# Selecting the 256th largest score by counting, with gates in four rows and a router in column groups

## The diff under test

From 512 keys up (tiles 3 to 7) the threshold is built bit by bit: after one pass for the sign, 31 counting passes each compare all scores with a candidate, count, and keep or drop one bit; closing passes rank ties and make the mask. Gate weights are multiplied with `w_mq` and `w_mk` once, at the start, so that the gates come directly from `uT` as rows, one partition per head, and scans and exponents work on four partitions. The GLA block product takes two heads at once. The router's eight products go to four column groups of 32, and one product with `fold` adds them up.

```diff
+            def bits_begin(n, K, sc):
+                count, sign2, sign, want = [found[0:n, i:i + 1] for i in range(1, 5)]
+                V.memset(least[0:n], 2.0)
+                step(TS(mark[0:n, 0:K], sc, 0.0, None, ALU.is_ge, ALU.add, accum_out=count))
+                step(TS(sign2, count, float(TOPK_P), 2.0, ALU.is_ge, ALU.mult))
+                TS(sign, sign2, -1.0, None, ALU.add)
+                step(TS(want, sign2, (2 * TOPK_P - K - 1) / 2, float(K - TOPK_P + 1), ALU.mult, ALU.add))
+                step(TS(sc, sc, sign, None, ALU.mult))
+
+            def bits_next(n, K, sc, i):
+                count, accept, want = found[0:n, 1:2], found[0:n, 5:6], found[0:n, 4:5]
+                part, weight = (least_hi[0:n], 1 << (14 - i)) if i < 15 else (least_lo[0:n], 1 << (30 - i))
+                step(TS(mark[0:n, 0:K], sc, least[0:n], None, ALU.is_ge, ALU.add, accum_out=count))
+                step(TS(accept, count, want, float(weight), ALU.is_ge, ALU.mult))
+                if i == 14:
+                    V.memset(least_lo[0:n], 1 << 15)
+                step(STT(out=part, in0=accept, scalar=-max(weight / 2, 1.0), in1=part, op0=ALU.add, op1=ALU.add))
+
+            def bits_end(n, K, sc):
+                count, sign, edge = found[0:n, 1:2], found[0:n, 3:4], found[0:n, 6:7]
+                m = mark[0:n, 0:K]
+                TS(edge, least[0:n], sign, None, ALU.mult)
+                step(TS(sc, sc, sign, None, ALU.mult))
+                step(TS(m, sc, edge, None, ALU.is_gt, ALU.add, accum_out=count))
+                step(TS(m, sc, edge, None, ALU.is_equal))
+                step(V.tensor_tensor_scan(m, m, m, count, ALU.add, ALU.max))
+                step(TS(m, m, float(TOPK_P), None, ALU.is_gt))
+                step(STT(out=m, in0=sc, scalar=edge, in1=m, op0=ALU.is_ge, op1=ALU.is_gt))
+                step(STT(out=sc, in0=sc, scalar=edge, in1=m, op0=ALU.is_gt, op1=ALU.max))
+                step(TS(sc, sc, -1.0, -NEG, ALU.add, ALU.mult))
...
-                        step(V.max(top8[0:n], sc))
-                        step(V.match_replace(sc, top8[0:n], sc, NEG))
+                        if by_bits(t):
+                            bits_next(n, K, sc, i)
+                        else:
+                            step(V.max(top8[0:n], sc))
+                            step(V.match_replace(sc, top8[0:n], sc, NEG))
...
 # TensorE, route
-                            last = mmul(MA[0:n, 0:NE], yT[:, k, 0:n], wr[:, k, :], start=(k == 0), stop=(k == KD - 1))
+                            last = mmul(MA[32 * (k % 4):32 * (k % 4) + 32, 0:n], wr[:, k, :], yT[:, k, 0:n], start=(k < 4), stop=(k >= 4))
...
+                    if s == 1:
+                        pe.wait_ge(S("parts_ready"), t + 1)
+                        mmul(MA[0:n, 128:128 + NE], picked[:, 0:n], fold[:], start=True, stop=True).then_inc(S("route_ps"), 1)
...
 # TensorE, recur
+                        gates_t = RB[0:GR, WC:WC + n]
+                        for h in range(H):
+                            mmul(gates_t, wgu[:, h, :], uT[:, h, 0:n], start=(h == 0), stop=False)
+                        for h in range(H):
+                            last = mmul(gates_t, wgv[:, h, :], mp[0:HC + 1, h, 0:n], start=False, stop=(h == H - 1))
...
-                        for b in range(3 * H):
-                            last = mmul(RB[0:n, 0:8], srcs[b // H][0:HC, b % H, 0:n], wif[:, b, :], start=(b == 0), stop=(b == 3 * H - 1))
...
-                        for h in (0, 2, 1, 3):
-                            b = 64 * (h % 2)
-                            if h == 1:
-                                step(last)
-                            last = mmul(RA[0:n, 128 * h:128 * h + n], qkT[b:b + 64, 2 + h // 2, 0:n], qkT[b:b + 64, h // 2, 0:n], start=True, stop=True)
+                        for p in range(2):
+                            last = mmul(h4(RA, n, n)[:, 2 * p:2 * p + 2], qkT[:, p, 0:n], qkT[:, 2 + 2 * p:4 + 2 * p, 0:n], start=True, stop=True)
...
-                            last = mmul(RB[:, 128 * h:128 * h + n], sm(n, GATES + h).to_broadcast([n, 128]), ident[0:n, 0:n], start=True, stop=True)
...
-                            last = mmul(RB[:, 128 * h:128 * h + n], sm(n, LF + h).to_broadcast([n, 128]), ident[0:n, 0:n], start=True, stop=True)
...
-                            last = mmul(RB[:, 128 * h:128 * h + n], sm(n, LF + h).to_broadcast([n, 128]), upper[0:n, 0:n], start=True, stop=True)
+                            last = mmul(RB[0:HC, 128 * h:128 * h + n], ident[0:H, h:h + 1].to_broadcast([H, HC]), row_w[:, 0:n], start=True, stop=True)
...
+                            arg = RB[0:n, 128 * h:128 * h + n]
+                            pick = ident[0:H, h:h + 1].to_broadcast([H, n])
+                            mmul(arg, pick, row_c[:, 0:n], start=True, stop=False)
+                            last = mmul(arg, row_i[:, 0:n], pick, start=False, stop=True)
...
 # VectorE, recur
+                        step(TT(row_f[:, 0:n], row_f[:, 0:n], row_ln[:, 0:n], ALU.subtract))
+                        V.tensor_tensor_scan(row_m[:, 0:n], row_f[:, 0:n], row_i[:, 0:n], m0[g][:], ALU.add, ALU.max)
+                        step(V.tensor_tensor_scan(row_c[:, 0:n], row_f[:, 0:n], row_f[:, 0:n], 0.0, ALU.add, ALU.min))
...
-                        for h in range(H):
-                            ins = V.tensor_tensor_scan(mm[:, h, 0:n], h4(RB, 128, n)[:, h], mi[:, h, 0:n], m0[g][:, h:h + 1], ALU.add, ALU.max)
```

More of the change, by code:

```diff
@@ L51 @@
 NEG = -1.0e30
+BITS_FROM = 512
+IG = 32
+GR = IG + H
 OUTSIDE = -3.0e38
@@ L79, in selects, with by_bits @@
     return keys(t) > (TOPK_P if t < NPT else TOPK_S)
+def by_bits(t):
+    return t < NPT and keys(t) >= BITS_FROM
 def score_units(t):
@@ L143, in build @@
         ps = [ctx.enter_context(nc.psum_tensor(f"bank_pair{i}", [128, 1024], F32)) for i in range(4)]
-        ones = keep("ones", [128, 128])
+        ones = keep("ones", [128, 1])
         chosen_sum = keep("chosen_sum", [128, NE])
@@ L179 @@
 NWIN = 3
+FOLD_SLOT = 14
 LOGIT_SLOT = [0, 1, 3, 5]
@@ L233, in trunk @@
         wmq, wmk = sb("wmq", [HC, H, HC]), sb("wmk", [HC, H, HC])
-        wif = sb("wif", [HC, 3 * H, 2 * H])
-        bif = sb("bif", [128, 2 * H])
-        wr, br = sb("wr", [128, KD, NE]), sb("br", [128, NE])
+        wgu = sb("wgu", [HC, H, GR])
+        wgv = sb("wgv", [HC + 1, H, GR])
+        wr, br = sb("wr", [128, KD, 32]), sb("br", [128, NE])
+        fold = sb("fold", [128, NE])
         x0 = sb("x0", [128, 2, D])
@@ L295, in trunk @@
         kc = sb("kc", [128, H, HC])
-        mi = sb("mi", [128, H, 128])
-        mm = sb("mm", [128, H, 128])
+        decay = sb("decay", [HC, H])
         mw = sb("mw", [128, H, 128])
@@ L381, in project @@
                         half += 1
+                    if t == 0 and s == 1:
+                        with nc.allow_non_contiguous_dma("small vectors"):
+                            for dst, src in fold_loads:
+                                sp.dma_start(dst, src).then_inc(S("fold_loaded"), 16)
                     if t == 0:
@@ L388, in project @@
                         sp.dma_start(x0_d[128 * t:128 * t + n], x0[0:n, t % 2, :]).then_inc(S(f"x0_stored{t % 2}"), 16)
+                    if s == 16 and t == 0:
+                        sp.wait_ge(S("consts"), 1)
+                        with nc.allow_non_contiguous_dma("small vectors"):
+                            for dst, src in late_loads:
+                                sp.dma_start(dst, src).then_inc(S("vec_loaded"), 16)
                     if s == 8:
@@ L755, in project, with fold_gates @@
                     yield
+            def fold_gates():
+                for s in range(SLOTS_T):
+                    if s == FOLD_SLOT:
+                        act.wait_ge(S("wT_ps"), 1)
+                        copy(qcT[:, :, 0:HC], h4(RA, HC, HC))
+                        A.mul(kcT[:, :, 0:HC], h4(RB, HC, HC), HC ** -0.5).then_inc(S("wT_ready"), 1)
+                    if s == FOLD_SLOT + 1:
+                        act.wait_ge(S("wg_ps"), 1)
+                        folded = RA[0:HC, 0:2 * H * H].rearrange("p (h g) -> p h g", h=H)
+                        for gate0, at in ((H, 0), (0, IG)):
+                            copy(wgu[:, :, at:at + H], folded[:, :, gate0:gate0 + H])
+                            last = copy(wgv[0:HC, :, at:at + H], wif[:, 2 * H:3 * H, gate0:gate0 + H])
+                        last.then_inc(S("wg_ready"), 1)
+                    yield
             def attend(t):
@@ L1142, in recur @@
                     if s == 11:
[L1144 to L1150, removed]
+                        dve.wait_ge(S("arg_ps"), t + 1)
+                        TT(mw[0:n, :, 0:n], h4(RB, n, n), minmask[0:n, 0:n].unsqueeze(1).to_broadcast([n, H, n]), ALU.min).then_inc(S("arg_ready"), 1)
                     if s == 12:
                         dve.wait_ge(S("qk2_ps"), t + 1)
```

(33 more changed lines are left out.)

169 lines of the change are left out of this document (92 added, 77 removed).

## What the kernel has to compute

```python
def _dsa_attend(q, qi, wi, qpos, k, v, ki, topk):            # group A, per block of 128 queries; topk = 256
    admissible = (jnp.arange(S)[None, :] // CHUNK) <= qchunk[:, None]
    rel = jax.nn.relu(jnp.einsum('bthd,bsd->bths', qi, ki) * D_I ** -0.5)
    iscore = jnp.einsum('bth,bths->bts', wi * H_I ** -0.5, rel)
    iscore = jnp.where(admissible[None], iscore, -jnp.inf)
    _, sel = lax.top_k(iscore, topk)                          # then softmax attention over the chosen keys
...
def mlstm_chunk(q, k, v, ig, lf, C0, n0, m0):                 # group C; group B (gla_chunk) is alike, with decays per channel
    Fc = jnp.cumsum(lf, axis=1)
    a = Fc + m0[:, None]
    Dm = jnp.where(causal, Fc[:, :, None] - Fc[:, None, :] + ig[:, None, :], -jnp.inf)
    m = jnp.maximum(a, jnp.max(Dm, axis=2))
    w_in = jnp.exp(Dm - m[:, :, None])
    w_st = jnp.exp(a - m)
    qk = jnp.einsum('btd,bsd->bts', q, k) * w_in              # per head
    num = qk @ v + w_st[..., None] * (q @ C0)
    ...
    qc, kc = u @ w_mq, (u @ w_mk) * HD_C ** -0.5              # u: silu of a causal convolution
    gates = concat([qc, kc, vc]) @ w_if + b_if                # ig = gates[:4], lf = log_sigmoid(gates[4:])
    y = concat([ya, yb, yc]) @ w_out
    x = layer_norm(ALPHA * x + y)
...
    s = jax.nn.sigmoid(x @ w_router)                          # 16 experts; two per token, within the best group of four
```

## Where the time went without the edit

| | before |
|---|---|
| median of 3 runs | 1380.88 us (1375.57 to 1395.33) |
| the profiled execution's own time | 1375.65 us |
| span of the profile | 1373.9 us, mean granted TensorE clock 0.878 |
| TensorE busy (PE) | 1193.0 us, 87%, 6141 instructions |
| VectorE busy (DVE) | 727.6 us, 53%, 1742 instructions |
| ScalarE busy (ACT) | 408.2 us, 30%, 861 instructions |
| GpSimd busy (POOL) | 407.9 us, 30%, 439 instructions |
| HBM traffic | 206.97 MB read, 31.74 MB written |

### Its profile

How to read it: one execution, slowest core, us unless ns; L and a number is a source line. 1 busy time by engine, 2 the same in 40 slices (tenths; PEclk the granted TensorE clock), 3 DMA queues, 4 the chain that set the end, 5 groups by cost and what they waited for, 6 DMA issues and landing times. The chain is left out here.

```text
span 1373.9 us, 16707 instructions
## 1 busy us (share of the span) xinstructions
PE 1193.0 (87%) x6141; PEld 800.2 (58%) x6141; DVE 727.6 (53%) x1742; ACT 408.2 (30%) x861; POOL 407.9 (30%) x439
## 2 busy tenths in 40 slices
PE   4899799999999999999999989868973499999960
PEld 2466475575575565575566558545742477877840
DVE  0014222677877789789789979895253000000006
ACT  1152331431531531522432243214211121122116
POOL 7112104405215305405501440121022233233216
PEclk9999899999999999999989957765575699999985
DMA  9975852763654553543435334330001599999935
GB/s 269 325 247 167 307 179 80 243 180 110 208 163 122 189 160 103 177 141 92 159 116 158 100 121 134 112 135 16 16 31 25 137 321 304 315 302 302 297 80 218
DMA packets 151781, 235.63 MB, mean 172 GB/s; under 512 B 22859, under 2 KB 125170, under 8 KB 151570
## 3 DMA queue, kind: packets, MB, share of 16 engines
q1 hardware_dynamic: 139394, 203.09, 46.5%
q0 software_dynamic: 10544, 31.06, 9.2%
q10 hardware_dynamic: 1760, 0.40, 0.1%
HBM read 206.97 MB, written 31.74 MB: 174 GB/s over the span
## 5 line engine op out<-in xcount | busy, mean ns | idle before, releaser
L1249 PE MATMUL bank_pair<-win,xT 128*128 128x384 f32 (+3 forms) x1024 | 389.2, 530 | 13.9 <-DMA win<-in_w_in 12.8
L1249 PEld LDWEIGHTS bank_pair<-win,xT 128*128 128x128 f32 x1024 | 195.0, 198 | 153.9 <-issue 64.2
L947 DVE MAX8 top<-score 128x8 f32<-128x384 f32 (+6 forms) x201 | 175.0, 871 | 4.2
L948 DVE MATCH_REPLACE8 score<-top,score 128x384 f32<-128x384 f32 (+6 forms) x201 | 172.0, 856 | 0.0
L1350 PE MATMUL bank_pair<-w_out,yT 128*128 128x512 f32 x256 | 116.3, 608 | 0.0
L598 POOL TENSOR_TENSOR small<-small,pexp 128x4 f32<-128x4 f32 (+1 forms) x9 | 9.4, 1047 | 339.7 <-DVE small L1137 339.7
L1350 PEld LDWEIGHTS bank_pair<-w_out,yT 128*128 128x128 f32 x256 | 49.2, 196 | 62.4 <-issue 61.2
L1721 DVE TENSOR_TENSOR hT<-gate,bank_pair 128x160 f32<-128x160 f32 x32 | 10.3, 321 | 128.8 <-ACT gate L1679 128.8
L1316 PEld LDWEIGHTS bank_pair<-va,pT 128*128 128x128 f32 (+1 forms) x296 | 48.6, 237 | 30.9 <-ACT pT L655 18.2
L1201 PE MATMUL bank_pair<-ident,lm 128*128 128x128 f32 (+2 forms) x156 | 29.5, 323 | 40.1 <-POOL lm L540 20.2
L1316 PE MATMUL bank_pair<-va,pT 128*128 128x64 f32 (+1 forms) x296 | 52.7, 327 | 13.0 <-ACT pT L655 13.0
(11 more groups left out here) (350 smaller groups left out, 2055.8 us busy)
## 6 DMA issues: line engine op xcount, KB each, us to landing
win<-in_w_in SPq DMA_DIRECT2D x90, 768.0 KB, 4.5
win<-in_w_in SPq DMA_DIRECT2D x18, 1024.0 KB, 5.3
win<-in_w_in SPq DMA_DIRECT2D x18, 840.0 KB, 5.6
win<-in_w_in SPq DMA_DIRECT2D x18, 800.0 KB, 4.4
wg<-in_w_exp_gate SPq DMA_DIRECT2D x12, 1024.0 KB, 17.8
wu<-in_w_exp_up SPq DMA_DIRECT2D x12, 1024.0 KB, 22.6
wd<-in_w_exp_down SPq DMA_DIRECT2D x12, 1024.0 KB, 18.0
x<-in_x_prompt SPq DMA_DIRECT2D x8, 512.0 KB, 7.4
```

Of the source, the lines that this page charges most:

```text
L947: step(V.max(top8[0:n], sc))
L948: step(V.match_replace(sc, top8[0:n], sc, NEG))
L1249: last = mmul(zb[0:n, 0:w], xT[:, kk, 0:n], win[:, i % NWIN, k, 0:w], start=(kk == 0), stop=(kk == KD - 1))
```

## On the chip

Change in run time: -4.7%.

| | before | after |
|---|---|---|
| median | 1382.45 us (1375.57 to 1395.33) | 1318.59 us (1314.89 to 1321.31) |
| profiled execution, its span | 1375.65 us, 1373.9 us | 1314.89 us, 1313.2 us |
| mean granted TensorE clock | 0.878 | 0.889 |
| TensorE busy | 1193.0 us | 1127.3 us |
| VectorE busy | 727.6 us | 661.7 us |

The ratio is 0.9526, with a 95% interval of 0.9451 to 0.9601: faster by 4.7%. The medians here are over four runs of each kernel.

What follows compares the result with a forecast made beforehand. TensorE was taken to bound the first six tiles, VectorE's selection the last prompt tile with its handover. The terms, 20 + 25 + 8 - 3 = 50 us less, gave 1331 us, 1298 to 1366 in 8 of 10 cases.

Steps and rivals of the forecast that it cites:

- TensorE bounds the trunk's first tiles: Trunk's first six tiles: TensorE, busy 98 of 100 us from 300 us, was read as the bound.
- The third term: Start of the kernel: folding the gate weights was to cost 3 us.
- TensorE's term: TensorE's passes in the trunk: 3 us a tile less, 20 us over seven tiles.
- the short ones cancel: TensorE's short passes, each tile: some 66 removed and about 67 added, at 0.13 us each, were to cancel.
- The router's term: Router on TensorE: its sixteen-column passes go, 18.6 us in seven tiles, 2.7 us a tile.
- VectorE's term: Selection: 25 us gained on the path in the last prompt tile, 8 us from shorter TensorE waits in middle tiles.
- the price of the pass: Counting pass in the selection: a scalar pass over 1024 keys at 694 ns, making a bit 1.2 us.
- the relief lies on the path: Last prompt tile: 25 us of the selection's 33 us were counted on the path, as TensorE's work ends last.
- The rival that was named: Counting at MATCH_REPLACE8's pace, one-column steps and longer gate chain hold TensorE every tile: 1395 us; slower was given 0.06.

## Afterwards

### Why the prediction was right, and where it was not

**The main cause.** The change made the kernel 4.7% faster (ratio 0.9526, 0.9451 to 0.9601) because the new gates and the new products of the gated linear attention (GLA) take work out of TensorE, which bounds the trunk, and because with both of them TensorE loses less time to a lowered clock. With the selection left as before, all other parts together gave a ratio of 0.956, the gates alone 0.9827 and the GLA products alone 0.9855, while the counting selection alone gave 0.9943. Over the eight turns of the trunk (from one tile to the next) that were cut out of the traces, TensorE's work at full clock fell from 733.2 us to 693.4 us and the time that it lost to a lower granted clock from 78.6 us to 54.4 us; together that is 64.0 us, and idle time gave 2.6 us back.

**The total.** 1331 us was forecast, with 1298 to 1366 us, and 1318.59 us measured. Direction and range held, and so did the reading that TensorE bounds the trunk's first tiles. But the sum gave 20 us to TensorE and 33 us to VectorE's selection, and the first was far too small, the second far too large; that these two errors nearly cancel is luck. The third term, 3 us for folding the gate weights at the start, was about right: TensorE's work before tile 0's turn grew from 67.0 to 71.2 us.

**TensorE's term was too small.** The forecast priced every short pass at 0.13 us, found 66 removed and 67 added, let them cancel, and kept 20 us, all of it the router's. Measured in the two stretches, the gates alone took 17.0 us of full-clock work out of TensorE (733.2 to 716.2 us), the GLA products alone 15.9 us (to 717.3 us), and all three parts 39.0 us (to 694.2 us). The failed step is "the short ones cancel". The count was nearly right: one turn shows 426 passes before and 408 after. But the 67 added ones held the router's 18 new passes, whose 16 old ones had been priced apart; without the router 66 went and 46 came, which at the forecast's own 0.13 us is 2.6 us a turn. And a count of passes is not their time: the eight GLA products of a turn that give its output (weights by values, queries by state) are as many as before and had no term, but where they alternated between 128 and 64 rows of the array they started every 0.39 us, and over 128 rows throughout every 0.22 us, 1.4 us a turn less. With 1.3 us for the router that makes an estimate of 5.3 us a turn, 42 us over eight, against 39.8 us measured.

**The router's term was off the path.** The forecast kept its 2.7 us a tile as gain. Its sixteen passes did fall, from 1.96 us to 0.65 us in the same tile. With the router put back the kernel took 1311.65 us, a ratio of 0.9534, which is no difference; what the passes save seems to be waited out, since TensorE's wait for VectorE before the logits was 27.3 us with the old router and 37.5 us with the new one, in one trace of each. The Trainium skill, "TensorE: Matmul & The Clock Gate", section "Part 3: Packing small matmuls — row/col tiling", says that products on different column tiles of the array run at the same time; the trace agrees: four passes in four column groups start within 0.02 us and the next four 0.11 us later, where before each pass started 0.11 us after the last.

**VectorE's term was too large.** Forecast were 33 us less on the path, 25 of them in the last prompt tile, from a scalar pass of 694 ns over 1024 keys and 1.2 us a bit. Two steps failed: the price of the pass, and that the relief lies on the path. The closing mask, from which it was taken, does run at 693 ns; the pass that also sums took 1276 ns, and a bit 1.82 us, so that 31 bits and the opening and closing passes come to about 68 us in the last prompt tile against 81 us of rounds. At 512 keys there is no gain left: 31 bits of 1.29 us and 8 us of other passes are 48 us, and 32 rounds of 1.46 us (with the load of the values) were 47 us. With the selection alone the kernel was 8 us faster by its ratio of 0.9943 (0.9909 to 0.9977), and beside the other parts it changed the ratio from 0.956 to 0.9526, within the intervals. The rival that was named, a counting pass as slow as MATCH_REPLACE8 (1208 ns) whose steps hold TensorE, came true in its conditions, 1276 ns and a new wait of 37.5 us (below), and not in its time, since the other parts save more. The Trainium skill, "VectorE: DVE Perf Modes", section "The perf-mode tier table", gives fp32 `tensor_scalar` in SBUF twice the pace of `tensor_tensor`; the mask pass agrees (0.52 ns for each further key, against 1.04 ns in a closing pass that reads two tensors, 752 ns at 512 keys and 1285 ns at 1024). The summing form, which the table doesn't list, does not (1.04 ns).

**The clock was not in the sum.** With the gates alone TensorE lost 30.7 us to the clock in the first five turns, twice the 15.2 us of before (another trace with the same gates and GLA products as before lost 21.2 us), so that these turns took 499.3 us against 498.6 us, although 11 us of work were gone. There the clock fell from 1.00 to about 0.5 in the middle of the 64-row GLA products, right behind products with four rows, after 1.63 busy us in 1.69; five of thirteen falls came in or right behind these products. With the GLA products over all rows as well none of six falls came there, and those turns lost 12.0 us. With those GLA products but the old gates, four of ten falls came right behind the old gates' eight-column products. The clock granted over whole executions shows the same beyond single traces: 0.866 to 0.881 in the kernel before, 0.868 to 0.873 with the gates alone, 0.872 to 0.881 with the GLA products alone, but 0.877 to 0.890 with both (selection as before) and 0.885 to 0.889 in the kernel after. By these the gates alone lose about as much to the clock as the kernel before, and not twice as much; only with both parts is less lost. So the GLA products are worth more beside the new gates than alone: put back in the changed kernel they cost 2.9% (0.9819 against 0.9526), alone in the kernel before they gave 1.5% (0.9855). The intervals of these ratios are 0.7 to 0.8 points to either side, so the size of the difference is rough. Why the clock falls at these products and in some tiles only is not shown. The Trainium skill, "TensorE: Matmul & The Clock Gate", section "Part 1: The HAM clock gate (the "warmup" mystery)", says that the clock follows how busy the array was of late and has two levels, 1.2 and 2.4 GHz; both levels show in the traces here (1.00 and 0.50), but the falls named came where the timeline was full, so that waits alone do not tell when it comes.

**The new wait.** The closing passes of the selection stand right ahead of the step on which TensorE's logits wait: 37.5 us in eight waits, 26.9 us with the selection alone, 6.3 us with all but the selection and 2.8 us before. Spread over the slots they let that wait fall to 5.3 us, but the kernel took 1316.02 us, 0.9502: the waits came up in other places. In the last three turns the changed kernel lost 40.2 us to the clock, against 58.5 us with the old selection; why was not settled, and the latter trace is of the longest of four executions (granted clock 0.878, the others 0.877 to 0.890), so the difference may be that execution's.

### What to carry to other kernels

Where TensorE is nearly full, price small products by the time from one start to the next in the timeline, with their rows and not only their count, and where the old passes of a part are priced apart, leave its new ones out of the rest as well. Look up the granted clock behind runs of products with few rows or columns: here it fell behind them with the engine busy, and the full products that came next paid. Price a new vector operation by its own form: a pass with a running sum is not the pass without it. When two rewrites are made together, undo each in the whole and try each alone; where the two answers differ, look for what the parts share, here the clock. Compare single traces only with the spread of their kernel's executions beside them.

### What the runs showed of the hardware that was not expected

- GLA products that alternate between 128 and 64 rows start 0.39 us apart; over 128 rows throughout, with the same columns, 0.22 us.
- The granted clock fell from 1.00 to about 0.5 while TensorE was busy for 1.63 of 1.69 us, in GLA products of 128 and 64 rows right after products with four rows; eight projection passes then took 4.97 us, against 2.75 us at full clock. With TensorE busy it also fell, from 1.00 to 0.50, at four-row products without any of 64 rows and, in kernels with the old gates, behind products of eight columns.
- The scalar pass with a sum takes 1.04 ns for each further key (742 ns at 512, 1276 ns at 1024), without the sum 0.52 ns (426 and 693 ns).
